# Where the root of the norm is applied: from the operand to the products, with dummy products ahead of x

## What was changed

- The operand keeps x times the gain through units 0 to 55, the small product and the gates. The second split and POOL's 16 multiplications are gone. VectorE multiplies each unit's sums by the root on the way out of PSUM, in place of ACT's copies.
- ACT's Squares move behind the splits of unit 0, one behind each high part of unit 1. The norm's sum moves from behind unit 1 to behind unit 3. The norm and units 4 to 6 use banks 7, 5, 6 and 4, so that none of these waits for a copy.
- The root is kept in DRAM (`kept_root`) and read back for the gates. There VectorE multiplies into SBUF, and ACT's sigmoid works in SBUF one gate later.
- At the very start POOL fills 257 columns with ones; TensorE then runs 20 products on them in plain f32 into bank 7, and ACT one copy of a single column, ahead of which its table is loaded.

The diff, cut:

```diff
-        SQ0, RT0 = PT + 40 * T, PT + 36 * T
+        SQ0, RT0 = PT + 40 * T, OT + 15 * T
...
+        def a_bank(n):
+            return ps[:, {JOB["norm0"]: 7, JOB["A"] + 4: 5, JOB["A"] + 5: 6, JOB["A"] + 6: 4}.get(n, n % 4), :]
...
-                if n >= 4 or not isinstance(it, int):
+                if n >= JOB["A"] + 7 or not isinstance(it, int):
                     pe.wait_ge(evac[n % 4], it * (mj // 4) + n // 4)
...
+            pe.wait_ge(sum0_step, 1)
+            for i in range(20):
+                mm(ps[:, 7, 0:P], at(SQ0, P), at(SQ0 + P, P), start=True, stop=True)
             for u in range(2 * RING):
-                split_unit(0, 4, S0["A"] + u, JOB["A"] + u, h0={0: SCALED0, RING: NORMED0}.get(u))
-                if u == 1:
+                split_unit(0, 4, S0["A"] + u, JOB["A"] + u, h0=None if u else SCALED0)
+                if u == 3:
                     norm_sum(0)
...
+            act.wait_ge(sum0_step, 1)
+            A(at(SQ0 + 2 * P, 1), at(SQ0 + 2 * P, 1), ACT.Copy)
             act.wait_ge(p_in, 16)
...
                 high_part(act, 0, 0, S0["A"], i)
-                A(at(SQ0 + 4 * i * T, 4 * T), at(XT + 4 * i * T, 4 * T), ACT.Square).then_inc(sq_ready, 1)
             for u in range(RING):
                 for q in range(RING):
-                    for k in range(4 * q, 4 * q + 4) if u == RING - 1 else ():
-                        wait_quarter(act, 0, 0, S0["A"] + u, q)
-                        act.wait_ge(h_normed, k + 1)
-                        high_of_h(k, HRAW)
                     high_part(act, 0, 0, S0["A"] + u + 1, q)
-                if u == 1:
-                    root(0, RT0)
+                    if u == 0:
+                        A(at(SQ0 + 4 * q * T, 4 * T), at(XT + 4 * q * T, 4 * T), ACT.Square).then_inc(sq_ready, 1)
+            root(0, RT0)
...
-                A(blk(GT, u), bank(n)[:, 0:T], ACT.Sigmoid).then_inc(evac[n % 4], 1)
+                if u:
+                    wait_evac(act, JOB[f"gate{u - 1}"])
+                    A(blk(GT, u - 1), blk(GT, u - 1), ACT.Sigmoid).then_inc(gate_on, 1)
...
+            nc.gpsimd.memset(at(SQ0, 2 * P + 1), 1.0).then_inc(sum0_step, 1)
...
-            pool.wait_ge(root_ready, 1)
-            for k in range(KT):
-                nc.gpsimd.tensor_tensor(blk(HRAW, k), blk(XT, k), at(RT0, T), ALU.mult).then_inc(h_normed, 1)
...
+            wait_evac(pool, JOB["A"])
+            pool.dma_start(kept_root, at(RT0, T)).then_inc(root_kept, 16)
...
+            pool.wait_ge(root_kept, 16)
+            pool.wait_ge(sq_copied, 1)
+            pool.dma_start(at(RT, T), kept_root).then_inc(root_kept, 16)
...
+            def scaled_out(it, j, u0=0):
+                n = JOB["A"] + u0 + j
+                wait_quarter(dve, it, 4, S0["A"] + u0 + j, RING - 1)
...
-            for u in range(RING):
+            for u in range(2 * RING):
                 for q in range(RING):
-                    for k in range(4 * q, 4 * q + 4) if u == RING - 1 else ():
-                        low_of_h(k, NORMED0, HRAW)
                     low_part(dve, 0, 0, S0["A"] + u + 1, q)
...
+                    if u == 4:
+                        scaled_out(0, q)
+                if u >= 4:
+                    scaled_out(0, u)
...
             def conv(it, j):
                 n = JOB["A"] + 24 + j
+                scaled_out(it, j, 24)
...
+                if u == 0:
+                    dve.wait_ge(root_kept, 32)
+                wait_quarter(dve, 0, 0, S0["gates"] + u, RING - 1)
+                V.tensor_tensor(blk(GT, u), bank(n)[:, 0:T], at(RT, T), ALU.mult).then_inc(evac[n % 4], 1)
```

More of the change, by code:

```diff
@@ L268, in build @@
         acts = nc.dram_tensor("acts", (N_KEYS // EG, P, EG * T), F32, kind="Internal").ap()
+        kept_root = nc.dram_tensor("kept_root", (P, T), F32, kind="Internal").ap()
         gate_rows = gates.rearrange("a b (t o) -> (a b t) o", o=1)
@@ L437, in wait_quarter @@
             eng.wait_ge(quarter_done, it * (4 * m) + (4 * split_index(s) + q + 1))
-        SCALED0, NORMED0, SCALED1, NORMED1, SCALED2 = (KT * i for i in range(5))
+        SCALED0, SCALED1, NORMED1, SCALED2 = (KT * i for i in range(4))
+        def a_bank(n):
+            return ps[:, {JOB["norm0"]: 7, JOB["A"] + 4: 5, JOB["A"] + 5: 6, JOB["A"] + 6: 4}.get(n, n % 4), :]
         def wait_slot(eng, it, m, s, back=0):
@@ L648, in norm_sum @@
                     pe.wait_ge(c_in, 16)
-                pe.wait_ge((sum0_step, sum1_step, sum2_step)[r], (15, 31, 15)[r])
-                mm(bank(n)[:, 0:T], ones, at((SQ0, SUM1, SUM2)[r], T), start=True, stop=True).then_inc(pe_job, 1)
+                pe.wait_ge((sum0_step, sum1_step, sum2_step)[r], (16, 31, 15)[r])
+                mm(a_bank(n)[:, 0:T], ones, at((SQ0, SUM1, SUM2)[r], T), start=True, stop=True).then_inc(pe_job, 1)
             def products(out, wh, wl, xh, xl, start, stop):
@@ L668, in split_unit @@
                             pe.wait_ge(h_low, h0 + k + 1)
-                        last = products(bank(n)[:, 0:T], ckh(q)[:, kk * P:(kk + 1) * P], ckl(q)[:, kk * P:(kk + 1) * P],
+                        last = products((a_bank if isinstance(it, int) else bank)(n)[:, 0:T], ckh(q)[:, kk * P:(kk + 1) * P], ckl(q)[:, kk * P:(kk + 1) * P],
                                         xs[0](k), xs[1](k), k == 0, k == KT - 1)
@@ L1194, in root @@
                     act.wait_ge(c_in, 16)
-                A(at(dst, T), bank(n)[:, 0:T], ACT.Sqrt, bias=eps, scale=1.0 / D_MODEL).then_inc(evac[n % 4], 1)
+                A(at(dst, T), a_bank(n)[:, 0:T], ACT.Sqrt, bias=eps, scale=1.0 / D_MODEL).then_inc(evac[n % 4], 1)
             def high_of_h(k, src=XT, gain=G_MIX):
@@ L1240, in silu @@
                 dst = at(dst + it * 4 * T, SEQ) if isinstance(it, int) else arena[:, bass.ds(it * (4 * T) + dst, SEQ)]
+                act.wait_ge(conv_acc, it * 4 + j)
                 A(dst, at(CACC + ((j + 1) % 2) * SEQ, SEQ), ACT.Silu).then_inc(conv_out, 1)
[L1243 to L1251, removed]
+            dense_steps(act, S0["A"] + 24, 1, high_part, lambda it, j: j and silu(it, j), False, False)
+            dense_steps(act, S0["A"] + 28, 5, high_part, lambda it, j: silu(it, j + 4), False, False)
             silu(0, 24)
-            each_block("A", 2, ACT.Copy, PT, n0=48, first=False)
+            dense_steps(act, S0["A"] + 48, 2, high_part, lambda it, j: None, False)
+            for u in range(52, 56):
+                wait_evac(act, JOB["A"] + u)
             act.wait_ge(p_in, 16)
-            n = JOB["small"]
-            wait_done(act, n)
-            A(at(SC + 4608, T, 24), bank(n)[0:24, 0:T], ACT.Copy).then_inc(evac[n % 4], 1)
             A(at(ALE, 8), par(G_ALOG, 8), ACT.Exp).then_inc(sm_e, 1)
@@ L1390, in _ @@
                 high_part(act, 0, 0, S0["up"], q)
+            wait_evac(act, JOB["gate31"])
+            A(blk(GT, 31), blk(GT, 31), ACT.Sigmoid).then_inc(gate_on, 1)
             for u in range(16):
@@ L1705, in _ @@
                     conv(it, j)
-            dense_steps(dve, S0["A"] + 48, 2, low_part, lambda it, j: None, False)
+            dense_steps(dve, S0["A"] + 48, 2, low_part, lambda it, j: scaled_out(it, j, 48), False)
             smx = at(SMX, 72).rearrange("p (c k) -> p c k", c=3)
             smu = at(SMU, 72).rearrange("p (c k) -> p c k", c=3)
-            dve.wait_ge(ws_in, 16)
+            n = JOB["small"]
+            wait_done(dve, n)
+            V.tensor_tensor(at(SC + 4608, T, 24), bank(n)[0:24, 0:T], at(RT0, T, 24), ALU.mult).then_inc(evac[n % 4], 1)
             wait_done(dve, JOB["smallt"])
@@ L1841, in _ @@
                 wait_done(dve, n)
+                if q == 3:
+                    dve.wait_ge(root_kept, 16)
                 V.tensor_copy(ot3[:, 8 + 2 * q:10 + 2 * q, 0:SEQ], bank(n).rearrange("p (h t) -> p h t", h=2)).then_inc(evac[n % 4], 1)
@@ L2059, in _ @@
                         low_part(dve, 0, 0, S0["gates"] + u + 1, q)
+                n = JOB[f"gate{u}"]
+                if u == 0:
+                    dve.wait_ge(root_kept, 32)
+                wait_quarter(dve, 0, 0, S0["gates"] + u, RING - 1)
+                V.tensor_tensor(blk(GT, u), bank(n)[:, 0:T], at(RT, T), ALU.mult).then_inc(evac[n % 4], 1)
                 if u == 0:
```

36 lines of the change are left out of this document (14 added, 22 removed).

## What the kernel has to compute

```
h = rmsnorm(x, g)                    # x * rsqrt(mean(x*x) + eps) * g, one root per token
proj = h @ w_in                      # 2048 -> q, k, v, forget, conv input, decay, z, gates
ga = sigmoid(proj[..., gate A])      # 2048 columns each
gb = sigmoid(proj[..., gate B])
x += (ga * (o_fox @ w_up_fox) + gb * (o_gdn @ w_up_gdn)) @ w_out
```

## Where the time went without the edit

| what | value |
|---|---|
| three timed runs, median (lowest to highest) | 2814.61 us (2813.96 to 2818.78) |
| the profiled execution | 2811.58 us |
| its span, first to last instruction | 2809.9 us |
| mean granted clock of TensorE | 0.978 |
| busy: PE, PEld | 2737.6, 2636.3 us |
| busy: DVE, ACT, POOL | 1854.9, 1269.7, 681.1 us |
| share of PE in the chain that ended last | 95% |
| DMA | 588.94 MB, mean 210 GB/s |

### Profiler output for the unedited kernel

How to read it: one execution, slowest core, us unless ns; L and a number is a source line. 1 busy time by engine, 2 the same in 40 slices (tenths; PEclk the granted TensorE clock), 3 DMA queues, 4 the chain that set the end, 5 groups by cost and what they waited for, 6 DMA issues and landing times.

```text
span 2809.9 us, 57406 instructions
## 1 busy us (share of the span) xinstructions
PE 2737.6 (97%) x22089; PEld 2636.3 (94%) x22089; DVE 1854.9 (66%) x3523; ACT 1269.7 (45%) x2204; POOL 681.1 (24%) x557
## 2 busy tenths in 40 slices
PE   7999989979999999999999999999999999999999
PEld 6999957878878999999999999999999999999999
DVE  7467646545355667578886444445888888888875
ACT  5455433032333445455455444444444444444463
POOL 5300013000000013000678888770111111111110
PEclk9999979998999999999999999999999999999999
DMA  6554425645766567846777777787666666666643
GB/s 220 182 179 179 180 81 176 230 179 206 279 257 240 185 243 263 278 161 206 206 205 203 203 203 203 204 228 254 228 227 227 227 226 225 225 225 225 225 165 121
DMA packets 168094, 588.94 MB, mean 210 GB/s; under 512 B 53586, under 2 KB 86626, under 8 KB 115378
## 3 DMA queue, kind: packets, MB, share of 16 engines
q1 hardware_dynamic: 104098, 539.96, 54.5%
q0 software_dynamic: 45840, 26.10, 5.1%
q10 hardware_dynamic: 18048, 21.50, 2.2%
HBM read 543.36 MB, written 44.13 MB: 209 GB/s over the span
## 4 chain that ended last, share of the span: by engine, by line
PE 95%; DVE 3%; ACT 1%; DMA 0%; issue 0%; POOL 0%; SPq 0%; POOLq 0%; DVEq 0%; ACTq 0%
PE ps L654 28%; PE ps L655 28%; PE ps L656 28%; PE ps L891 1%; PE ps L999 1%; PE ps L731 1%; PE ps L715 1%; DVE split L1641 1%; PE ps L1036 1%; PE ps L876 1%; DVE split L459 1%; PE ps L707 1%; PE ps L1044 1%; PE ps L1178 1%; DMA arena<-in_vx 0%
## 5 line engine op out<-in xcount | busy, mean ns | idle before, releaser
L459 DVE TENSOR_TENSOR split<-arena,split 128x512 fp32r<-128x512 f32 x1632 | 1197.8, 738 | 760.9 <-ACT split L454 747.0
L454 ACT ACTIVATE split<-arena 128x512 fp32r<-128x512 f32 x1632 | 1026.2, 631 | 1270.5 <-PE ps L656 1268.9
L654 PE MATMUL ps<-split 128*128 128x264 f32 x4224 | 1218.4, 288 | 31.1 <-DVE split L459 27.2
L655 PE MATMUL ps<-split 128*128 128x264 f32 x4224 | 1207.9, 286 | 0.0
L656 PE MATMUL ps<-split 128*128 128x264 f32 x4224 | 1206.8, 286 | 0.0
L654 PEld LDWEIGHTS ps<-split 128*128 128x128 f32 x4224 | 806.6, 191 | 55.8 <-issue 30.0
L655 PEld LDWEIGHTS ps<-split 128*128 128x128 f32 x4224 | 807.1, 191 | 0.6
L656 PEld LDWEIGHTS ps<-split 128*128 128x128 f32 x4224 | 803.1, 190 | 0.0
L654 PE MATMUL ps<-rounded,split 128*128 128x264 f32 x2304 | 656.5, 285 | 5.9 <-DVE split L459 5.9
L655 PE MATMUL ps<-rounded,split 128*128 128x264 f32 x2304 | 656.6, 285 | 0.0
L656 PE MATMUL ps<-rounded,split 128*128 128x264 f32 x2304 | 652.9, 283 | 0.0
(11 more groups left out here) (339 smaller groups left out, 1512.8 us busy)
## 6 DMA issues: line engine op xcount, KB each, us to landing
arena<-in_wd SPq DMA_DIRECT2D x279, 1024.0 KB, 5.0
arena<-in_vd SPq DMA_DIRECT2D x128, 1024.0 KB, 4.8
arena<-in_kx SPq DMA_DIRECT2D x64, 512.0 KB, 4.6
gates<-arena ACTq DMA_DIRECT2D x32, 528.0 KB, 3.2
acts<-arena SPq DMA_DIRECT2D x32, 528.0 KB
arena<-acts SPq DMA_DIRECT2D x32, 528.0 KB, 5.7
arena<-gates SPq DMA_DIRECT2D x32, 528.0 KB, 6.8
arena<-in_vx SPq DMA_DIRECT2D x32, 512.0 KB, 6.9
```

What stands on the lines that cost most here:

```text
L454: nc.scalar.activation(ckh(q), at(WR + (s % 4) * D_MODEL + q * QW, QW), ACT.Copy).then_inc(hi_ready, 1)
L459: nc.vector.tensor_tensor(ckl(q), at(WR + (s % 4) * D_MODEL + q * QW, QW), as_f32(ckh(q)), ALU.subtract).then_inc(lo_ready, 1)
L654: mm(out, wh, xh, start=start, stop=False)
L655: mm(out, wh, xl, start=False, stop=False)
```

## Measured

The kernel now needs 0.53% less time.

| | before | after |
|---|---|---|
| median of 11 runs each (lowest to highest) | 2815.43 us (2807.67 to 2818.97) | 2799.63 us (2790.18 to 2805.80) |
| the profiled execution, its span | 2811.58, 2809.9 us | 2797.98, 2796.3 us |

After over before is 0.9947, with a 95% interval of 0.9934 to 0.9959: the changed kernel is faster by 15.8 us in the medians and by 13.6 in the two profiled executions. The forecast was 2799.0 in a range of 2795 to 2807.

The account below looks back on a forecast made before the run. TensorE, working in 97% of the span, bounds the kernel, so only its idle time can be won. Gains 6.3 (units 0 and 1) + 8.7 (unit 4) + 0.5 (gates) = 15.5 us; forecast 2799 us, range 2795 to 2807.

Parts of the forecast that it names:

- Unit 0: First unit: with Squares behind its splits, its last quarter starts at about 17.1 us instead of 24.17.
- rival 2: Only unit 4 is gained: incoming transfers, not POOL, stretch the first quarters, unit 0 no earlier; 2805 us, chance 0.06.
- Unit 1: Second unit: last quarter starts at 23.3 us, unit 2 at 25.2 instead of 31.5; gain 6.3 us.
- the full-stop reading of the lock: VectorE beside POOL: loser waits out the other's whole instruction; low part 1.60 us, gain 5.9; forecast used 1.23 instead.
- Dummies and early table: Kernel start: 20 dummy products and early ACT table load cost nothing and by themselves give nothing that lasts.
- rival 1: Units 0 and 1: clock stays low, gain there 3.5 at most, down to 0.6; 2802 to 2805 us, chance 0.11.
- Unit 4: First unit on the normalized operand before: its waits and low clock go, 14.5 - 5.8 = 8.7 us gained.
- Convolution: 24 first-stage units: VectorE's multiplication and waits take 0.6 to 0.7 of 1.9 us spare, costing nothing.
- the unbroken row: Units 2 to 55: products run as one unbroken row; otherwise the prediction calls itself wrong.
- Rival 3: VectorE becomes the bound in the convolution; at 3.0 us in all, 11 us slower, 2826 us; chance 0.04.
- Gates: First gate: TensorE waits for low part and multiplication, not ACT's sigmoid; gain 0.5 us, within -0.5 and +1.3.
- rival 4: Gates: the root's return lags behind pages and holds the first gate some us; 2802 to 2804 us, chance 0.07.

Follow-up runs that it names:

- e3: Changed kernel with ACT's Squares put back between the splits of unit 0; median 2807.18 us, 0.9966 of the kernel before.
- e4: Changed kernel with Squares back between unit 0's splits, but POOL's sums begin only when unit 0's low parts are done; one run, 2800.3 us.
- e1: Changed kernel without the 20 dummy products, memset and early copy kept; median 2799.06 us, 0.9934 of the kernel before.
- e2: Changed kernel without the early one-column copy that loads ACT's table; one run, 2802.72 us.
- e8: Changed kernel with the four Squares spread over units 1 and 2, one behind every second high part; 2801.09 us, 0.9935 of the kernel before.
- e10: Changed kernel with one more unused VectorE multiplication of 264 columns in each convolution unit; one run, 2803.55 us.
- e7: Changed kernel with one more unused VectorE multiplication of 2038 columns in each convolution unit; 2844.05 us, 1.0096 of the kernel before.
- e6: Changed kernel with one more unused VectorE multiplication of 1056 columns in each convolution unit; one run, 2811.3 us.
- e9: Kernel before with only the Squares moved behind the splits of unit 0; one run, 2817.63 us.
- e5: Kernel before with only the 20 dummy products and the early table copy added; one run, 2813.67 us.

## Review

### Why the prediction was right, and where it was not

- *Unit 0* held: the last quarter forecast at 17.1, measured at 16.87, with VectorE's low parts at 1.70. e3 and e4 show the cause, POOL's adds beside VectorE, and so rule out rival 2, which put the stretch on the transfers.
- *Unit 1* met its times: 23.3 forecast for its last quarter and 23.28 measured, unit 2 at 24.85 against 25.2. The gain is 31.54 - 24.85 = 6.7 us where I had 6.3. That the last quarter fits to 0.02 is luck, as two errors cancel. ACT waits 0.80 us for the unit's first weights and starts at 16.81, where I had 16.3 and no such wait. Its Square and high part then take 1.50 us a quarter and not 1.68 (high parts at 16.81, 18.32, 19.82 and 21.31), as neighbouring instructions overlap. Against the full-stop reading of the lock speaks the row itself: 1.26 for a low part beside POOL.
- *Dummies and early table*: no lasting gain, as forecast (e1, e2). The reasons that I gave for the dummies missed. I doubted that they keep the clock up through the wait ahead of the second quarter; in the changed kernel's profile they did, across 1.17 us, where I had expected about 2.1. And I took the level to have no weight, because unit 1 is held by its operands in any case. In e8 that was so: with the clock at 0.50 from 13.3 to 16.6 us, unit 2 began at 24.42. In e10, whose instructions up to there are those of the changed kernel, it was at 0.50 from 13.5 to 20.2, and unit 2 began at 25.91, 1.1 us later than in the changed kernel. So rival 1 has a price after all, which the changed kernel's profile did not pay and another run of the same instructions did.
- *Unit 4* held: no wait, 14.5 - 5.8 = 8.7 us gained. The reciprocal ends at 40.92, 1.8 ahead of unit 5's start, and the low part that comes behind it is in time. No run leaves out the second split without also changing the banks, so how much of the 8.7 needs the other banks stays open.
- *Convolution*: TensorE waits once, at 298.43, which costs 0.6 us, so "cost nothing" and the unbroken row held but for that. The step behind it was mis-sized. I had 1.9 us spare, 0.6 to 0.7 of them used, so 1.2 left; e7 shows 1.02 left in the written-out units and 0.37 in the loop's. The spare time was read from written-out units, and the stage is mostly a loop, whose units take 0.62 longer on VectorE. Rival 3 was therefore nearer than I said: 0.4 us more per unit would have begun to cost, and e6's 1.17 ate the whole gain at the mark (362.5, where the kernel before has 360.4), that is a multiplication and waits of 1.8 us in all, not 2.5.
- *Gates*: 1.33 to 0.69, 0.6 gained where I had 0.5. The root's return held nothing up, so rival 4 fell.
- *The sum*: 6.7 + 8.7 + 0.6 = 16.0 by the rows, less the 0.6 in the convolution, so 15.4, where 15.5 was forecast: unit 1's 0.4 too little and the break's 0.6 too much nearly cancel. The mark shows 14.8 ahead of the gates, which is 6.7 + 8.7 - 0.6. Medians show 15.8 in all. The two profiles show 13.6; one stretch behind the first stage alone scatters by 7 us, so a single pair of runs could not have told 13.6 from 15.8.

### What to carry to other kernels

Before costing a new stretch of work on an engine at nothing, read its spare time from the units that are most of the stage, the loop's, and not from the first ones, which may be written out. When a shared resource stretches a critical engine, move the other work to where the engine it disturbs has a later partner, and check that whoever needs the moved result is moved too: here the late Squares without the late norm gave nothing. What a removed instruction is worth ends at the next wait that does not hang on it: a table load of 1.28 us ahead of ACT's first split was worth nothing, as ACT waits 0.6 us for the second part of x with or without it (e2). And read a mark of a few tenths beside the landing of the loads in the same profile, before an edit gets the credit for it.

### What the runs showed of the hardware

- VectorE and POOL slow each other, in part and both ways. VectorE's four low parts of x took 1.71 us alone and 3.67 beside POOL's adds, a low part of weights 0.68 and 1.26. Six of POOL's adds took 5.16 us, 0.86 each, with VectorE idle (e9); fifteen took 17.24, 1.15 each, mostly beside low parts of weights (the changed kernel).
- The same six VectorE instructions take 0.62 us longer in a hardware loop than written out (2.99 against 2.37). The only wait that the rows name is one of 0.27 for the multiplication's result.
- With the dummies the granted clock was at 1.00 from about 6 us on. It stayed there over a wait of 1.17 to 1.79 us ahead of the second quarter in five runs and over one of 2.87 in e3, up to 19 us. It fell at about 13.4 in e8 and e10, behind waits of 1.89 and 1.80, and at about 14.6 in e5, behind one of 2.73. So the length of that wait alone did not tell whether it fell.
